# Root-mean-square norms summed with tokens in partitions, and constant TensorE products spread between their steps, in a two-layer diffusion backbone

## The diff under test

In norms 1 to 6 the squares become the stationary operand and one column of the constant matrix the moving one, so the sums come out with tokens in partitions, one column for each block of 128 tokens. Root and reciprocal work on those 2 or 4 columns. VectorE then multiplies the identity by each column (`token_roots`), and TensorE casts the result back to all partitions (`norm_cast`) into bank `R`, from which VectorE reads the factors. The runs of constant products get shorter, and some are placed between the sums of channel tiles, between the products of the logits, ahead of the counts and ahead of the gather.

```diff
@@ -214,6 +214,7 @@
         prT = view(M, 11264, 2, 4, P)
         rs = view(M, 11264, TOK)
         sd = view(M, 11776, TOK)
+        dg = view(M, 11776, 4, P)
         gt = view(M, 12800, 2, TOK)
         gt3 = view(M, 12800, 3, TOK)
         tmp = view(M, 13824, TOK)
@@ -245,6 +246,7 @@
         mean = sb("mean", [P, P])
         sel = sb("sel", [P, 2])
         eps = sb("eps", [P, 1])
+        root = sb("root", [P, 2, 4])
         tab = sb("tab", [1, 1])
         vec = sb("vec", [P, 2, V_ALL])
         cc = sb("cc", [P, KT, 2])
@@ -266,6 +268,7 @@
         T = [ctx.enter_context(nc.psum_tensor(f"T{i}", [P, 512], F32)) for i in range(2)]
         O = [ctx.enter_context(nc.psum_tensor(f"O{i}", [P, 512], F32)) for i in range(2)]
         cols_bank = T + O
+        R = S[1]
 
 
         raw_full = [sem(f"raw_full{i}") for i in range(2)]
@@ -279,6 +282,7 @@
         row_copied, cols_done, mod_ready = sem("row_copied"), sem("cols_done"), sem("mod_ready")
         sq_done, sum_done, sd_done = sem("sq_done"), sem("sum_done"), sem("sd_done")
         sq_added = sem("sq_added")
+        dg_done, cast_done = sem("dg_done"), sem("cast_done")
         scaled, affine, h_split = sem("scaled"), sem("affine"), sem("h_split")
         x_upd = sem("x_upd")
         ob_split, m_split = sem("ob_split"), sem("m_split")
@@ -659,7 +663,10 @@
             def norm_root(n, N):
 
                 act.wait_ge(sum_done, 8 * (n + 1))
-                act.activation(sd[:, 0:N], O[1][:, 0:N], ACT.Sqrt, bias=eps[:]).then_inc(sd_done, 1)
+                if n == 0:
+                    act.activation(sd[:, 0:N], O[1][:, 0:N], ACT.Sqrt, bias=eps[:]).then_inc(sd_done, 1)
+                else:
+                    act.activation(root[:, 0, 0:N // P], O[1][:, 0:N // P], ACT.Sqrt, bias=eps[:]).then_inc(sd_done, 1)
 
             def square(src, n, k, N):
 
@@ -1023,9 +1030,18 @@
                 dve.tensor_tensor(rs[:, 0:N], sq[:, 0, 0:N] if k == 1 else rs[:, 0:N], sq[:, k % 2, 0:N], ALU.add
                                   ).then_inc(sq_added, 2 if k == 1 else 1)
 
+            def token_roots(n, N):
+
+                dve.wait_ge(sd_done, n + 1)
+                own.link(dve.reciprocal(root[:, 1, 0:N // P], root[:, 0, 0:N // P]))
+                for b in range(N // P):
+                    dve.tensor_scalar(dg[:, b, :], ident[:], root[:, 1, b:b + 1], float(D), ALU.mult, ALU.mult).then_inc(dg_done, 1)
+                dve.wait_ge(cast_done, n)
+
             def scale_step(n, which, N, k):
 
                 ns = N // SEQ
+                factor = R if n else rs
                 if k >= 2:
                     dve.wait_ge(affine, aff[0] + (k - 1) * ns)
                     if n < 6:
@@ -1033,7 +1049,7 @@
                 for s in range(ns):
                     c = slice(SEQ * s, SEQ * s + SEQ)
                     ins = dve.scalar_tensor_tensor(gt[:, k % 2, c], xm[:, s, k, :], am[:, 2 * which, k, s:s + 1],
-                                                   rs[:, c], ALU.mult, ALU.mult)
+                                                   factor[:, c], ALU.mult, ALU.mult)
                     if s == ns - 1:
                         ins.then_inc(scaled, 1)
                     else:
@@ -1072,8 +1088,7 @@
                 aff[0] += KT * 2
 
             def prenorm(n, l, which, N):
-                dve.wait_ge(sd_done, n + 1)
-                own.link(dve.reciprocal(rs[:, 0:N], sd[:, 0:N]))
+                token_roots(n, N)
                 for k in range(KT + 1):
                     if k < KT:
                         scale_step(n, which, N, k)
@@ -1094,7 +1108,7 @@
                     if k < KT:
                         if k >= 3:
                             dve.wait_ge(x_upd, 8 * pm[0] + k - 2)
-                        at[k] = own.mark(dve.tensor_tensor(gt3[:, k % 3, 0:N], src[:, k, 0:N], rs[:, 0:N], ALU.mult))
+                        at[k] = own.mark(dve.tensor_tensor(gt3[:, k % 3, 0:N], src[:, k, 0:N], R[:, 0:N], ALU.mult))
                     if k:
                         dve.wait_ge(dve_self, at[k - 1])
                         for s in range(N // SEQ):
@@ -1456,16 +1470,40 @@
                 for _ in range(n):
                     mm(bank[:, 0:P], mean[:], mean[:], start=True, stop=True)
 
+            def token_sums(src, N, first, last):
+
+                for b in range(N // P):
+                    ins = mm(O[1][:, b:b + 1], src[:, P * b:P * b + P], mean[:, 0:1], start=(first and b == 0), stop=(last and b == N // P - 1))
+                return ins
+
+            def norm_cast(n, N):
+
+                before = [0, 4, 8, 12, 16, 18][n - 1]
+                for b in range(N // P):
+                    pe.wait_ge(dg_done, before + b + 1)
+                    ins = mm(R[:, P * b:P * b + P], mean[:], dg[:, b, :], start=True, stop=True)
+                ins.then_inc(cast_done, 1)
+
             def norm_sum_added(n, N):
 
                 pe.wait_ge(sq_added, 7 * (n // 2) + 7)
-                mm(O[1][:, 0:N], mean[:], rs[:, 0:N], start=True, stop=False).then_inc(sum_done, 4)
+                token_sums(rs, N, True, False).then_inc(sum_done, 4)
                 pe.wait_ge(sq_done, 8 * n + 8)
-                mm(O[1][:, 0:N], mean[:], sq[:, 1, 0:N], start=False, stop=True).then_inc(sum_done, 4)
+                token_sums(sq[:, 1, :], N, False, True).then_inc(sum_done, 4)
+                keep_up(5)
+                norm_cast(n, N)
 
             def norm_sum(n, k, N):
                 pe.wait_ge(sq_done, 8 * n + k + 1)
-                mm(O[1][:, 0:N], mean[:], sq[:, k % 2, 0:N] if n else sq4[:, k % 4, 0:N], start=(k == 0), stop=(k == KT - 1)).then_inc(sum_done, 1)
+                if n == 0:
+                    mm(O[1][:, 0:N], mean[:], sq4[:, k % 4, 0:N], start=(k == 0), stop=(k == KT - 1)).then_inc(sum_done, 1)
+                    return
+                token_sums(sq[:, k % 2, :], N, k == 0, k == KT - 1).then_inc(sum_done, 1)
+                if k == KT - 1:
+                    keep_up(5)
+                    norm_cast(n, N)
+                else:
+                    keep_up(3 if N == TOK else 1)
 
             def ada_product(dst, w):
 
@@ -1708,27 +1746,30 @@
             pe.wait_ge(eps_ready, 3)
             start()
             mixer(0, 1, 0)
-            keep_up(28)
+            keep_up(12)
             for k in range(KT):
                 norm_sum(2, k, TOK)
-            keep_up(31)
+            keep_up(12)
             ffn()
-            keep_up(27)
+            keep_up(12)
             for k in range(KT):
                 norm_sum(4, k, TOK)
-            keep_up(31)
+            keep_up(12)
             mixer(1, 5, 2)
-            keep_up(16)
+            keep_up(6)
             for k in range(KT):
                 norm_sum(6, k, SEQ)
-            keep_up(31)
+            keep_up(5)
 
             for k in range(KT):
                 pe.wait_ge(affine, 3 * 2 * KT + k + 1)
                 for n in range(2):
                     ins = mm(O[0][:, NE * n:NE * n + NE], hfa[:, k, P * n:P * n + P], wr[:, k, :],
                              start=(k == 0 and n == 0), stop=(k == KT - 1 and n == 1))
-            ins.then_inc(rt_pe, 1)
+                if k == KT - 1:
+                    ins.then_inc(rt_pe, 1)
+                else:
+                    keep_up(1)
             for n in range(4):
                 for k in range(4):
                     c = 4 * (n % 2) + k
@@ -1736,6 +1777,7 @@
                                        hfa[:, c, P * (n // 2):P * (n // 2) + P], ident[:])
                 ins.then_inc(rt_pe, 1)
 
+            keep_up(4)
             pe.wait_ge(rt_dve, 2)
             A0, A1 = rt[:, 80:88], rt[:, 88:96]
             mm(O[0][:, 32:40], tri, A0, start=True, stop=True)
@@ -1744,6 +1786,7 @@
             mm(O[0][:, 48:56], ones, A0, start=True, stop=False)
             mm(O[0][:, 48:56], ones, A1, start=False, stop=True).then_inc(rt_pe, 1)
             mm(T[1][:, 0:NE], mean[:], mean[:, 0:NE], start=True, stop=True).then_inc(e_used, RAW_E)
+            keep_up(3)
             pe.wait_ge(ht_copied, 4)
             pe.wait_ge(e_onehot, 1)
             for k in range(KT):
```

## The computation

```python
def rmsnorm(x, g):
    y = x * lax.rsqrt(jnp.mean(x * x, axis=-1, keepdims=True) + 1e-6)
    return y * g

# each layer, for the latent tokens (context tokens likewise in layer 0)
hx = rmsnorm(x, g_pre_mix) * (1 + sc1) + sh1          # norms 0 and 4
x  = x + gt1 * rmsnorm(mixer(hx), g_post_mix)         # norms 1 and 5
hx = rmsnorm(x, g_pre_ffn) * (1 + sc2) + sh2          # norms 2 and 6
x  = x + gt2 * rmsnorm(channel_mixer(hx), g_post_ffn) # norms 3 and the last

# layer 1: channel_mixer
logits = hx @ w_router + b_router
top_v, top_e = lax.top_k(logits, 2)
gates = softmax(top_v)     # then: tokens sorted by expert, padded into blocks,
# each block: (silu(x @ w_g[e]) * (x @ w_u[e])) @ w_dn[e], times the gate, added back
```

## Baseline

| | before |
|---|---|
| median of three runs | 2317.41 us |
| the profiled execution's own time | 2325.32 us |
| its span in the profile | 2323.5 us |
| TensorE (PE) busy | 2260.5 us, 97% |
| VectorE (DVE) busy | 763.8 us, 33% |
| ScalarE (ACT) busy | 560.5 us, 24% |
| chain that ended last, by engine | PE 85%, DVE 9%, ACT 3%, issue 2%, DMA 1% |
| idle time of PE before its expert products (L1764 into S) | 1.4 us in 7168 |

### One profiled run, no edit

One profiled execution on the slowest core, in us unless ns is written; L12 is line 12 of the kernel. 1 busy time (PEld: TensorE's weight loads), 2 busy tenths in 40 slices (PEclk: granted clock), 3 DMA queues, 4 the chain that ended last, 5 costly groups with the idle time before them and its releaser, 6 DMA issues.

```text
span 2323.5 us, 55627 instructions
## 1 busy us (share of the span) xinstructions
PE 2260.5 (97%) x24638; PEld 1645.4 (71%) x24638; DVE 763.8 (33%) x1543; ACT 560.5 (24%) x1090; POOL 48.1 (2%) x63
## 2 busy tenths in 40 slices
PE   7999999999999999998999999999999999999999
PEld 4777877778678887868898986555555555555555
DVE  4465354543732223376647651000000000100002
ACT  4345343323322222234535430000000000000001
POOL 0000010000200000000011000000000000000000
PEclk8999999999999999999999989999999999999999
DMA  6323242224644344213333479999999999999992
GB/s 252 123 109 131 79 155 100 113 107 188 219 188 161 112 155 178 75 55 109 109 119 130 170 289 374 391 404 381 404 384 407 380 408 387 405 385 406 394 412 100
DMA packets 86185, 548.93 MB, mean 236 GB/s; under 512 B 10257, under 2 KB 13457, under 8 KB 25937
## 3 DMA queue, kind: packets, MB, share of 16 engines
q1 hardware_dynamic: 52880, 352.68, 39.4%
q10 hardware_dynamic: 28912, 178.14, 19.6%
q0 software_dynamic: 4176, 14.81, 2.0%
HBM read 529.08 MB, written 16.52 MB: 235 GB/s over the span
## 4 chain that ended last, share of the span: by engine, by line
PE 85%; DVE 9%; ACT 3%; issue 2%; DMA 1%; ACTq 0%; DVEq 0%; SPq 0%
PE S L1764 17%; PE O L1764 13%; PE pp L1439 9%; PE pp L1441 8%; PE pp L1440 8%; PE T L1764 8%; PE S L1439 2%; DVE wsp L971 2%; PE S L1440 2%; PE S L1441 2%; PE T L1440 2%; PE T L1441 2%; PE T L1439 2%; PE pp L1474 2%; PE T L1570 1%
## 5 line engine op out<-in xcount | busy, mean ns | idle before, releaser
L1764 PE MATMUL S<-slabs,M 128*32 128x256 f32 x7168 | 475.6, 380 | 1.4 <-issue 1.0
L971 DVE TENSOR_TENSOR wsp<-raw,wsp 128x1024 fp32r<-128x1024 f32 (+3 forms) x248 | 264.0, 1086 | 326.2 <-ACT wsp L631 325.0
L1764 PEld LDWEIGHTS S<-slabs,M 128*32 128x32 f32 x7168 | 231.3, 110 | 155.7 <-issue 13.4
L1439 PE MATMUL pp<-hx,wsp 128*128 128x512 f32 (+1 forms) x800 | 284.8, 356 | 20.2 <-DVE M L1182 4.7
L1764 PE MATMUL O<-slabs,M 128*32 128x256 f32 x5376 | 294.7, 379 | 0.0
L1394 DVE TENSOR_TENSOR M<-M,S 128x256 f32<-128x256 f32 x56 | 23.6, 421 | 807.0 <-ACT M L921 807.0
L1764 PE MATMUL T<-slabs,M 128*32 128x256 f32 x3584 | 279.2, 379 | 0.1
L1440 PE MATMUL pp<-hx,wsp 128*128 128x512 f32 (+1 forms) x800 | 277.4, 347 | 0.0
L1441 PE MATMUL pp<-hx,wsp 128*128 128x512 f32 (+1 forms) x800 | 277.3, 347 | 0.0
L1764 PEld LDWEIGHTS O<-slabs,M 128*32 128x32 f32 x5376 | 173.2, 110 | 114.9 <-issue 1.3
L631 ACT ACTIVATE wsp<-raw 128x1024 fp32r<-128x1024 f32 (+3 forms) x248 | 224.1, 935 | 30.7 <-PE pp L1441 19.6
(11 more groups left out here) (242 smaller groups left out, 2343.1 us busy)
## 6 DMA issues: line engine op xcount, KB each, us to landing
slabs<-in_w_moe SPq DMA_DIRECT2D x175, 1024.0 KB, 9.2
slabs<-in_w_moe ACTq DMA_DIRECT2D x161, 1024.0 KB, 9.2
raw<-in_w_main SPq DMA_DIRECT2D x84, 1024.0 KB, 5.0
M<-in_w_main SPq DMA_DIRECT2D x40, 1024.0 KB, 5.0
raw<-in_w_br SPq DMA_DIRECT2D x24, 512.0 KB, 3.6
xm<-in_w_main SPq DMA_DIRECT2D x8, 1024.0 KB, 5.2
raw<-in_w_dn SPq DMA_DIRECT2D x8, 768.0 KB, 4.2
moe_rows<-M POOLq DMA_DIRECT2D x14, 384.0 KB, 9.7
```

Source lines behind the costliest of these rows:

```text
L971: dve.tensor_tensor(wsp[:, slot, 1, 0:w], raw[:, rslot, half * w:half * w + w], wsp[:, slot, 0, 0:w], ALU.subtract).then_inc(lo_done, 1)
L1439: mm(dst, w_hi, x_hi, start=first, stop=False)
L1764: ins = mm(banks[g // 2][32 * c:32 * c + 32, 256 * (g % 2):256 * (g % 2) + 256], x(k, g), slab_e[i % RAW_E][:, 1024 * k + 256 * c:1024 * k ...
```

## Measured

The kernel needs nearly the same time, 0.27% less.

The changed kernel takes 2310.30 us (median of 11 runs, 2307.56 to 2321.26) against 2316.85 us of the kernel before timed beside it. The ratio is 0.9973, with a 95% interval of 0.9963 to 0.9984: 6.5 us faster, where 17 us were forecast.

The account below looks back on a forecast made before the run. The prediction took a chain of waits through every norm, then TensorE in the experts, as the bound. Gains of 4 x 2.1 + 0.8 + 10 = 19 us, less about 1.5 us for the clock, gave 2300 us, between 2292 and 2310.

Parts of the forecast that it names:

- Root and reciprocal on four columns save 2.1 us in each of norms 1 to 4, and 0.8 us in norm 5.: Norms 1 to 5: root and reciprocal on few columns give back about 2.1 us in each of 1 to 4, 0.8 in 5.
- A step is 1.40 us, just VectorE's 1.39 us for a tile: no gain, no loss.: Channel tile's sums: eight passes at 0.09 us, 0.72 us, plus six constant passes of 0.114 us, match VectorE's tile time.
- The strongest way to slower is that the one-column sums take the clock to its lower level in norms 2 and 4.: Norms 2 and 4: tile steps 2.8 us instead of 1.4, 11 us a norm; about 2325 us; chance of slower 0.05.
- The 1.5 us set aside for this in the sum: Whole kernel: about 1.5 us taken off the summed gain of 19 us for a clock that does not hold everywhere.
- end about 5.5 us earlier: Router's logits after norm 6: they follow the affine steps as they come and so end about 5.5 us earlier.
- At full clock transposes and counts save 1.5 us, the gather 2.7 us.: Routing after the logits: full clock instead of the 1.2 GHz level saves 1.5 us in transposes and counts, 2.7 in gather.
- About 10 us in all: Norm 6 and routing: earlier logits, 5.5 us, with transposes and counts, 1.5 us, and gather, 2.7 us, give about 10 us.
- The expert jobs have TensorE busy throughout, so their start moves the end one for one.: Expert stretch: TensorE is busy throughout, so any earlier start shortens the kernel by the same amount.

## Looking back

### Why the prediction was wrong: the direction held, the size was three times too large

The forecast was 2300 us, between 2292 and 2310; measured were 2310.3 us, 6.5 us under the 2316.85 us before. The main cause of the gain is the routing after norm 6: from norm 6's first scaling to the first expert product it takes 15.2 us instead of the 20.1 us of a second profile of the kernel before (21.6 us in its first, from which the forecast was made). Of these 4.9 us, 3.3 are in the counts and the gather, which now run at the 2.4 GHz level, and 1.6 in the logits, which now start while tiles are still being scaled. Norms 1 and 5 add 2.9 us.

Two steps of the prediction failed. The first priced the one-column sums too low: they cost TensorE 0.111 us a pass, as much as if they streamed 128 columns, and they let its clock fall. With 128 columns streamed instead of one and no constant products between the tiles, the kernel took 2301.6 us, 0.9928 of before; norms 2, 3, 4 and 6 were 8.1 us shorter than in the changed kernel, and norms 1 to 4 gave the 2.1, 2.0, 2.0 and 2.0 us that had been forecast for them. This is the larger part of the shortfall. The second put the gain of the stretch after norm 5 at 10 us, with logits that end 5.5 us earlier; even in that kernel, with the clock held in norm 6, it gave 4.3 us against the second profile of before (norm 6 0.7, routing 3.6) and 5.8 us against the first. That its time is near the 2300 us forecast is partly chance: its norms and routing sum to 13.2 us, and the rest of the 15.2 us lies in stages that the change leaves alone and in the scatter of the executions.

- **Root and reciprocal on four columns save 2.1 us in each of norms 1 to 4, and 0.8 us in norm 5.** Right for the step itself: 2.13 us in norm 1, 0.79 us in norm 5, and the time from last sum to first scaling fell from 4.1 to 2.2 us. In norms 2, 3 and 4 only 0.36, 0.37 and 0.36 us were left of it, for the next two reasons.
- **"A step is 1.40 us, just VectorE's 1.39 us for a tile: no gain, no loss."** This step failed. A one-column pass was taken at 0.09 us, from a window of 1.80 us in the router's logits that lists 20 instructions. A window also counts the instructions that lie across its ends: one of 1.56 us in the changed kernel's norm 2 lists 16 where 14 passes start. By their starts, the logits' passes of eight columns took 0.109 us (32 in 3.49 us, in the second profile of before), and a one-column pass 0.111 us. So the 14 passes of a tile, eight of sums and six of constant products, take 1.56 us. Eight tiles in a row give back some 1.5 us in norm 2 and again in norm 4. With one constant product a tile instead of three, the tiles did go at 1.39 us, for as long as the clock held.
- **"The strongest way to slower is that the one-column sums take the clock to its lower level in norms 2 and 4."** The mechanism was right, the place only in part. It fell in norm 6, at the sixth of eight tiles: that norm took 12.10 us instead of 9.62, a loss of 2.5 us that the sum didn't have. It fell after norm 3's sums too, for some 1.6 us (5.73 us against 4.10 us in a run where it held there). The 1.5 us set aside for this in the sum were too few. In norm 2 it held in the profiled execution of the change and fell in one of another kernel with the same norm 2, which took 27.3 us there instead of 16.9.
- **The logits "end about 5.5 us earlier".** This step failed. With norm 6 longer by 2.5 us, and the logits held to 0.67 us a tile by their own constant products where the tiles come every 0.53 us, they ended only 0.3 us earlier, counted from norm 5's first scaling, than in the profile that the forecast was made from.
- **"At full clock transposes and counts save 1.5 us, the gather 2.7 us."** The mechanism was right: the granted clock is 1.00 there and the gather takes 3.78 us instead of 6.06. The sizes were 1.3 and 2.3 us against the same profile. That the clock held through the transposes had luck in it. In the three kernels whose norm 6 ran at full clock with this routing, it fell in the transposes, and the routing took 16.5 us; in the two traced ones whose norm 6 ran low, it held, and the routing took 15.2 us. Why was not tried.
- **"About 10 us in all" for the stretch after norm 5.** This failed as the sum of the steps above: it was 3.9 us against the first profile of before, 2.4 us against the second (norm 6 +2.5, routing -4.9). When the clock falls in the routing of the kernel before is not fixed: one profile showed the logits at 4.76 us, another at 3.64 us, and 1.5 us less in the whole routing. One profile was taken for the typical case.
- **"The expert jobs have TensorE busy throughout, so their start moves the end one for one."** Right: the expert stretch took 913.8 us in seven of the eight profiles, whenever it began.

The two halves apart agree with this. The kernel before with only the routing's constant products placed anew was 3.0 us faster (ratio 0.9987, 0.9978 to 0.9996). The changed kernel with the routing put back was no different from before (1.0003, 0.9991 to 1.0015): norms 1 to 5 win 4.0 us by the changed kernel's trace, norm 6 takes 2.4 us of it back, and in four of eleven executions the time was 8 to 11 us longer at a lower mean clock. In the one of these that was traced, the clock fell in norm 2. Norm 6 alone put back to its old form took 9.58 us instead of 12.10 with the clock at 1.00, though the kernel's time (0.9966, 0.9953 to 0.9980) can't be told from the change's (0.9973, 0.9963 to 0.9984).

### What to carry to other kernels

When a reduction by TensorE is turned so that the data is the stationary operand, count its cost by the passes, and stream as many columns as are free: here 128 columns cost no more than one and spared the norms both the constant products between tiles and the lower clock. Take the time of a pass from the starts of a run of them, and not from the number of instructions that a window touches. Constant products placed between steps are work too; add them to the step and compare with what the other engines take for it. A stage in which the clock falls in some executions needs two profiles before its time is used as a term.

### What the runs showed of the hardware that was not expected

- A pass that streams one column took 0.111 us, one that streams 128 took 0.111 us, with 128 x 128 float32 stationary operands in both, at a granted clock of 1.00. At 0.50 a pass took 0.21 us.
- The granted clock fell to 0.50 while TensorE was busy 6.50 of 6.50 us (norm 6: the last one-column sums with a constant product between, and the constant products and the cast behind them), and stayed at 1.00 while it was busy 13.76 of 15.30 us (norm 2's sums with 128 columns streamed). The Trainium skill ("TensorE: Matmul & The Clock Gate", section "What's actually happening") has two levels, 1.2 and 2.4 GHz, and puts the choice down to how busy the PE has been; the two levels agree with the trace, but busy time as the profile counts it doesn't tell here which of them is granted.
- The same instructions in norm 2 took 16.94 us in one execution and 27.33 us in another, at granted clocks of 1.00 and 0.53.
- VectorE read the scaling factors from PSUM at no cost that shows: 128x512 products took 0.68 us from SBUF before and 0.68 us from PSUM after.
